# Where rounded weight pieces begin in SBUF: one residue modulo 256 bytes inside the experts, another outside

### What is the reference?

```python
def first_block(...):
    h = layer_norm(concat(meta, x))
    for i in range(2):
        u = h @ w_in[i]                      # attention, convolution and gates from u
        mix = (sigmoid(ga) * y_attn + sigmoid(gc) * y_conv) @ w_out[i]
        h = layer_norm(ALPHA * h + mix)
        f = swiglu(h, ...) if i == 0 else moe_swiglu(h, ...)   # 8 experts of width 1408, top 2
        h = layer_norm(ALPHA * h + f)

def second_block(...):
    for i in range(2):
        # modulation by c @ w_mod[i], feed-forward, attention with context, feed-forward
        a, v = split(u @ w_in); y = (silu(a) * v) @ w_out
```

### What does the change do?

The `WH` places become as long as the `WL` places. A new function `rounded` gives the part of a place that a piece uses: inside the experts a `WH` piece begins at the start of its place and a `WL` piece 128 bytes into it, outside it is the other way round. With that all pieces inside the experts begin at 128 modulo 256 bytes, and all others at 0. The constants lose a 128 x 128 matrix that nothing reads, 512 bytes for each partition, as many as the four longer places add; so the tiles between the places and the constants lie 512 bytes higher, and those behind stay.

```diff
@@
 PIECE_APART = 32
+APART = 16
@@
-C_ID, C_PERM, C_COS, C_SIN = 0, 128, 256, 512
-C_NAM, C_WAM, C_IOTA = 768, 832, 1344
-C_UPTO, C_SLOT = 1352, 1480
-C_ROW0, C_ROW1, C_J, C_END = 1608, 1616, 1624, 1648
+C_ID, C_COS, C_SIN = 0, 128, 384
+C_NAM, C_WAM, C_IOTA = 640, 704, 1216
+C_UPTO, C_SLOT = 1224, 1352
+C_ROW0, C_ROW1, C_J, C_END = 1480, 1488, 1496, 1520
@@
         for h in range(PIECE_SLOTS):
-            WH.append(sb(f"WH{h}", [P, PIECE_W], F32R))
+            WH.append(sb(f"WH{h}", [P, PIECE_W + PIECE_APART], F32R))
             WL.append(sb(f"WL{h}", [P, PIECE_W + PIECE_APART], F32R))
@@
-        sb("APART", [P, 16])
+        sb("APART", [P, APART])
@@
+        def rounded(p, slot):
+
+            at = (0, PIECE_APART) if p.name == "moe" else (PIECE_APART, 0)
+            return WH[slot][:, at[0]:at[0] + PIECE_W], WL[slot][:, at[1]:at[1] + PIECE_W]
+
         def piece_views(p, s, h):
@@
-            raw, wh, wl = RAW[:, p.raw(s), lo:hi], WH[slot][:, 0:hi - lo], WL[slot][:, 0:hi - lo]
+            raw, wh, wl = RAW[:, p.raw(s), lo:hi], *[w[:, 0:hi - lo] for w in rounded(p, slot)]
@@
-                    wh, wl = WH[slot][:, col:col + P], WL[slot][:, col:col + P]
+                    wh, wl = [w[:, col:col + P] for w in rounded(p, slot)]
@@
-                            wh, wl = WH[slot][:, x * 256:(x + 1) * 256], WL[slot][:, x * 256:(x + 1) * 256]
+                            wh, wl = [w[:, x * 256:(x + 1) * 256] for w in rounded(p, slot)]
```

### Where does the old version spend its time?

The page is one execution under the profiler, slowest core; times in us unless marked ns, Lnnn a source line. Parts: engine busy times, 40 slices in busy tenths (PEclk is TensorE's granted clock), DMA queues, the critical chain, the costliest instruction groups (busy, mean ns, idle before and its releaser), DMA issues.

```text
span 3026.5 us, 60446 instructions
## 1 busy us (share of the span) xinstructions
PE 2937.0 (97%) x25055; PEld 2784.6 (92%) x25055; DVE 2024.2 (67%) x3168; ACT 1676.7 (55%) x2858; POOL 419.2 (14%) x457
## 2 busy tenths in 40 slices
PE   8999999999999999999999999999999999998998
PEld 8888888889999999999889986999999999996998
DVE  6974447978888888873456637773577635778655
ACT  5654335658788888652444546552455424556544
POOL 0000005000200000320021511440013300141100
PEclk9999999999999999999999999999999999999999
DMA  6436878338999999846787521352455434561453
GB/s 244 147 140 258 335 267 279 112 126 305 330 357 355 375 348 355 301 159 227 288 315 255 193 98 57 140 182 94 160 199 199 160 113 163 199 206 37 144 198 105
DMA packets 127670, 645.03 MB, mean 213 GB/s; under 512 B 18237, under 2 KB 39101, under 8 KB 69862
## 3 DMA queue, kind: packets, MB, share of 16 engines
q1 hardware_dynamic: 117600, 621.41, 56.7%
q0 software_dynamic: 3776, 11.51, 1.2%
q10 hardware_dynamic: 6022, 8.26, 0.8%
HBM read 632.38 MB, written 16.81 MB: 215 GB/s over the span
## 4 chain that ended last, share of the span: by engine, by line
PE 81%; DVE 9%; DMA 4%; ACT 4%; issue 2%; SPq 0%; ACTq 0%; POOL 0%; DVEq 0%
PE PS L1172 49%; PE PS L1169 5%; PE PS L1170 5%; PE PS L1334 4%; PE PS L1333 4%; PE PS L1335 4%; DVE WL L2162 3%; PE PS L1213 2%; DMA RAW<-in_w_gu 2%; ACT WH L1698 1%; DVE CONV L2590 1%; PE PS L1561 1%; PE PS L1547 1%; PE PS L1575 1%; PE PS L1443 1%
## 5 line engine op out<-in xcount | busy, mean ns | idle before, releaser
L2162 DVE TENSOR_TENSOR WL<-RAW,WH 128x1024 fp32r<-128x1024 f32 (+1 forms) x1094 | 1283.7, 1179 | 680.1 <-ACT WH L1698 667.6
L1698 ACT ACTIVATE WH<-RAW 128x1024 fp32r<-128x1024 f32 (+1 forms) x1094 | 1087.1, 998 | 718.5 <-PE PS L1172 452.2
L1172 PE MATMUL PS<-UH,WH 128*128 128x256 f32 (+1 forms) x3808 | 1084.8, 285 | 30.1 <-DVE UL L2407 14.6
L1172 PE MATMUL PS<-UL,WH 128*128 128x256 f32 (+1 forms) x3808 | 1068.6, 281 | 0.0
L1172 PE MATMUL PS<-UH,WL 128*128 128x256 f32 (+1 forms) x3808 | 1068.4, 281 | 0.0
L1172 PEld LDWEIGHTS PS<-UH,WH 128*128 128x128 f32 x3808 | 720.1, 189 | 57.5 <-issue 28.3
L1172 PEld LDWEIGHTS PS<-UL,WH 128*128 128x128 f32 x3808 | 720.0, 189 | 0.6
L1172 PEld LDWEIGHTS PS<-UH,WL 128*128 128x128 f32 x3808 | 719.9, 189 | 0.0
L1172 PE MATMUL PS<-HIDH,WH 128*128 128x256 f32 (+1 forms) x880 | 247.7, 281 | 0.0
L1172 PE MATMUL PS<-HIDL,WH 128*128 128x256 f32 (+1 forms) x880 | 245.3, 279 | 0.0
L1172 PE MATMUL PS<-HIDH,WL 128*128 128x256 f32 (+1 forms) x880 | 245.2, 279 | 0.0
(11 more groups left out here) (293 smaller groups left out, 5176.7 us busy)
## 6 DMA issues: line engine op xcount, KB each, us to landing
RAW<-in_w_gu SPq DMA_DIRECT2D x291, 1024.0 KB, 5.3
RAW<-in_w_dn SPq DMA_DIRECT2D x104, 704.0 KB, 4.1
RAW<-in_w_dn SPq DMA_DIRECT2D x44, 1024.0 KB, 7.0
MRAW<-in_w_mod SPq DMA_DIRECT2D x36, 1024.0 KB, 7.0
CB<-in_w_mod SPq DMA_DIRECT2D x36, 1024.0 KB, 6.9
RAW<-in_w_in SPq DMA_DIRECT2D x30, 1024.0 KB, 8.6
RAW<-in_w_na SPq DMA_DIRECT2D x20, 1024.0 KB, 4.9
RAW<-in_w_dn SPq DMA_DIRECT2D x22, 768.0 KB, 5.9
```

Of the source, the lines that this page charges most:

```text
L1172: last = pe.matmul(ps, w, m, start=first, stop=final)
L1698: act.activation(wh, raw, ACT.Copy).then_inc(s_hi, 1)
L2162: dve.tensor_tensor(wl, raw, wh.bitcast(F32), ALU.subtract).then_inc(s_lo, 1)
```

### What were the times without the change?

| | before |
|---|---|
| time, median of 3 runs (us) | 3035.64 (3032.11 to 3036.16) |
| the profiled execution: time, span (us) | 3028.28, 3026.5 |
| mean granted TensorE clock | 0.992 |
| busy share of the span: TensorE products, weight loads | 97%, 92% |
| busy share: VectorE, ScalarE, GpSimd | 67%, 55%, 14% |
| chain that ended last: TensorE, VectorE, DMA, ScalarE | 81%, 9%, 4%, 4% |
| DMA traffic, mean | 645 MB, 213 GB/s |
| rounding on ScalarE (L1698), 1094 pieces, mean | 998 ns |
| rest on VectorE (L2162), 1094 pieces, mean | 1179 ns |

### What was predicted before the run?

The prediction took TensorE, 97% busy, to bound the kernel nearly everywhere. Gains of 5.5 us in the visits, 5.5 us in 272-column products and perhaps 2 us beside the modulation products made 13 us: 3022.5 us, range 3012 to 3035.

### Faster or slower?

New time over old: 1.0045, so close to no change.

| | before | after |
|---|---|---|
| time, median (us) | 3031.55 (3025.30 to 3036.16, 7 runs) | 3045.01 (3036.47 to 3057.09, 7 runs) |
| the profiled execution: time, span (us) | 3028.28, 3026.5 | 3051.93, 3050.1 |
| mean granted TensorE clock | 0.992 | 0.988 |

The kernel became slower: the ratio is 1.0045, 95% interval 1.0033 to 1.0057, some 13.5 us.

The account below looks back on a forecast made before the run.

Parts of the forecast that it names:

- The visits: Expert visits: of 4356 products, half take 3.7 ns less, giving 8.1 us, counted as 5.5 us after waits.
- the moment in the step: Rival for the split between a step's two pieces: it comes from the moment, not the place; then nothing changes.
- waits for weights: Expert visits: they also wait for weights (8.28 us on the chain at 890 us), so part of 8.1 us is lost.
- The 272-column products: Products such as the dense feed-forward's: 3216 counted, half at 3.4 ns less, giving 5.5 us.
- the faster one each time: Pieces of the visits get the first piece's residue, all others the second's; claimed the faster residue in each case.
- The 256-column steps beside the modulation products: Steps of 256 columns there show the same split in places and may add 2 us.
- The strongest way to the other side: Operands behind the pieces move 512 bytes: 272-column products lose 5.5 us, visits stay load-bound, 3042 us; slower overall had 0.08.

### Why was the prediction wrong?

The prediction forecast 3022.5 us, 13 us faster, and put most of its chance there; the kernel became 0.45% slower, 3045.0 beside 3031.6 us.

**The main cause.** TensorE has two steady rates for the 256-column products of the second block, 113.3 and 117.7 ns, at a granted clock of 1.00 and with no wait in between. A gapless row of products that starts at the slower one keeps it, unless a piece at 128 modulo 256 bytes is followed by one at 0. Before the change the two pieces of a step began at these two residues, and 46 of 62 such passages brought a slow row to 113.3 ns, so that 2021 of some 12,900 products were slow. With one residue for all pieces nothing does (0 of 322 boundaries): 8238 were slow, and 6217 more at 4.4 ns each are 27.4 us in the profiled executions, which lie 23.6 us apart. With the alternation put back in the second block alone the kernel took 3022.1 us (0.9976 of before) and had 2068 slow products; with one piece in eight at the other residue 3022.5 us and 2548; with all of that block's pieces at the other residue 3067.7 us and 12,448.

**The step that failed.** Of the long stretches in which products start 113.4 ns apart the prediction said: "There every piece runs at that rate, whichever place it lies in, so the change has nothing to give in such stretches." The rows of the last stretch, 168.78 us for 1488 products, were read as proof that both residues are fast. They showed that pieces at both residues are fast while the residues alternate. The stretch in which the change could do most harm was set to zero, since a rate was taken as a property of a place and not of the order of places. In its place the runs showed 175.27 us for these 1488 products after the change, 117.8 ns each, and 168.78 again with the alternation put back. The trace of before held the warning: first pieces at 117 to 118 ns next to others at 113 in this very block, as here in `fa1` (timeline of TensorE of the kernel before):

```profile
2337.74 0.28 PE L1172 MATMUL PS<-UH,WH 128*128 128x256 f32 x1
...
2340.45 0.28 PE L1172 MATMUL PS<-UH,WL 128*128 128x256 f32 x1
2340.56 0.28 PE L1172 MATMUL PS<-UH,WH 128*128 128x256 f32 x1
...
2342.83 0.28 PE L1172 MATMUL PS<-UH,WL 128*128 128x256 f32 x1
```

From 2337.74 to 2340.45 there are 23 intervals of 117.8 ns, a whole first piece at 128; from 2340.56 to 2342.83 there are 20 of 113.5, in the second piece, at 0; the next first piece, at the same residue as the slow one, is fast.

**The visits.** The forecast that both pieces would run at the first one's rate held: 114 and 113 ns after the change where a step before it had 113.8 and 117.5, so here the split went with the place and not with the moment in the step. The slow products of the visits fell from 2165 to 615. At 4.4 ns that is 6.8 us, beside 8.1 forecast before waits; most of the 615 lie in 23 of 138 rows that are slow from start to end. That part of the gain would be lost to waits for weights was right as well. How much is uncertain: 2.2 us came through in the profile after, and 6.3, 5.9 and 2.8 us in those of the kernels with the second block as before, with one piece in eight and with all pieces at 128, whose visits are the same; 5.5 were forecast. The chain from 685 to 1240 us tells where the rest went, before and after the change:

```profile
by line: PE PS L1334 23.1%; PE PS L1333 23.1%; PE PS L1335 22.8%; DMA RAW<-in_w_gu 10.4%; DVE WL L2162 5.7%; PE PS L1284 3.5%; DMA RAW<-in_w_dn 2.9%; ACT WH L1698 2.5%; PE PS L1294 2.2%; issue 1.5%; POOL TMP L1110 0.7%; PE PS L1223 0.7%; DV
```

```profile
by line: PE PS L1339 17.8%; PE PS L1341 17.6%; PE PS L1340 17.6%; DMA RAW<-in_w_gu 14.8%; DVE WL L2168 9.9%; DMA RAW<-in_w_dn 5.5%; ACT WH L1704 4.0%; PE PS L1290 3.1%; issue 2.9%; PE PS L1300 2.1%; DVE SILHT L2358 1.0%; PE PS L1229 0.8%; P
```

The transfers of expert weights from HBM go from 13.3% to 20.3% of this stretch of the chain, the visits' products from 69% to 53%.

**The 272-column products.** Their rate fell as forecast, from 126.7 to 123.2 ns in first pieces of the dense feed-forward. The size was off: 5.5 us were forecast, and the stages with them (the two input projections, the other two projections of the first layer and the dense feed-forward) are 1.8 us shorter in the profile after. The count in the sum was off too, 3408 and not 3216, worth 0.3 us. The dense feed-forward gave 1.0 us: its steps of 48 products take 6.12 us on the chain where they took 6.21, but a transfer of modulation weights stands on that chain too, with 9.40 us before and 9.87 us after the change. Where the rest of the term went is not shown. And "the faster one each time" did not hold for the 384 products of 256 columns in the last two projections of the first block: their first pieces had 118.6 ns and their second ones 120.0 before the change, and both have 120.0 after it.

**The 256-column steps beside the modulation products.** "May add 2 us": the stage that holds most of them, the second block's first feed-forward, became 3.3 us shorter, with 296 slow products in place of 1178.

**The strongest way to the other side.** The prediction named the 512 bytes by which the activations move (its 3042 us should be 3041, 3035.6 and 5.5). The kernel with the alternating second block has them and is 0.24% faster than before, so they cost nothing that shows. The measured slowdown came from another mechanism, which was not on the list.

**Spacing and start address.** The Trainium skill, "TensorE: Matmul & The Clock Gate", section "Back-to-back issue gap", gives N/2.4 + 2.5 ns as the gap of isolated matmuls at full clock, 109.2 ns as an estimate for 256 columns, and says that in a stream of weight loads and matmuls both set the spacing. The runs here show 113.3 and 117.7 ns in such a stream at a granted clock of 1.00; the measurement decides. That the spacing isn't set by the matmul's columns alone agrees with them. The Trainium skill, "SBUF — State Buffer", section "Operand start alignment", lets an fp32 operand start at any multiple of its 4 bytes; the runs use two such starts, 128 bytes apart, and differ by 1.5% in time (3067.7 us with all pieces of the second block at 128, 3022.1 us with the two starts in turn).

**What stays open.** Why TensorE has two steady rates, what makes a row start at one of them, and why the passage from 128 to 0 ends the slow one in 46 of 62 cases and not in the other 16, while the passage back does not bring it (2 changes from fast to slow in the whole second block before the change). All passages from 128 to 0 here lie between the two pieces of one step; none between two steps was tried. The medians of before and after lie 13.5 us apart and the profiled executions 23.6; rows that start at either rate from one execution to the next would fit that, but it is not shown, as one execution of the changed kernel was profiled.

### What carries over to other kernels?

When a trace shows two rates, ask whether the rate belongs to the place or to the order of places, before making all places alike: look in the stretches where nearly everything is fast for slow pieces that recover, and at which boundary they do. A share of busy time hides such a loss (products 279 of 280 us and weight loads 278 in both kernels here); count product starts in a fixed stretch, or divide a gapless stretch of the chain by its count. And make a layout change stage by stage: with the uniform residue in the first half and the visits, and the alternation kept in the second block, the kernel took 0.9976 of the time before.

### What did the runs show of the hardware?

TensorE's fp32r products of 128 x 128 by 256 columns have two steady spacings in the second block, 113.3 and 117.7 ns, with the same instructions, shapes and granted clock. A gapless row held the slow one for up to 1984 products, over 230 us. A boundary from a stationary piece at 128 modulo 256 bytes to one at 0 ended it in 46 of 62 cases before the change; boundaries within one residue never did (0 of 322 at 0 after the change, 0 of 473 at 128). With 272 columns the spacing went by the residue: 126.5 ns in first pieces and 123.4 in second ones before the change, 123.4 in both after it.
